# A decoder trunk on eight cores: the gated product of the per-layer embedding goes back to its PSUM bank instead of an SBUF ring buffer

## The chip, the cores and the metric

The kernel runs as one program on the 8 cores of one Trainium2 chip. The prompt group has 8 sequences of 2048 tokens and each core takes one; the sample group has 128 tokens and each core takes 16. There is no traffic between the cores. The time is the device time of the slowest core, in microseconds. Each core has TensorE (PE in the rows) for matrix products into PSUM, VectorE (DVE), ScalarE (ACT) and GpSimd (POOL) for the rest, and DMA queues fed by GpSimd and by SyncE (SP).

## The reference

Two layers are applied to the hidden state `h` (model width 1024), and a final RMSNorm. Cut to what matters here, one layer is:

```
n = rms_norm(h, g_mix);  h = h + concat(A(n), B(n), C(n)) @ w_out      # conv module, pooling mixer, short conv
m = rms_norm(h, g_mlp);  h = h + square(relu(m @ w_up)) @ w_down       # 1024 -> 4096 -> 1024
gate = sigmoid(rms_norm(h, g_ple) @ w_ple_gate)                        # 1024 -> 1024
h = h + gate * (p_i @ w_ple_proj)                                      # 256 -> 1024
```

The last line is the place of the change. The kernel writes the sigmoid as a tanh: `gate * p = 0.5 * (1 + tanh(x/2)) * p`.

## The kernel before, in words

**Layout.** A core's 2064 tokens lie along the free dimension and the channels along the 128 partitions, 8 chunks of 128 channels. `H` (f32, in SBUF) holds the hidden state all the time. The tokens are cut in two segments: the first has two tiles of 512 tokens, the second two tiles of 384 and one of 272. A pass is one layer on one segment, so there are four passes, numbered 0 to 3: layer 0 on both segments, then layer 1 on both.

**Order.** `schedule()` writes one list of steps, and every engine's program goes through that same list and issues its own part of each step. No engine reorders anything. So an engine that waits in one step holds up all its later steps.

**Gate steps.** For each chunk m and tile t of a pass there is one step `("ple", n, m, t)`, 16 in a pass with two tiles and 24 in a pass with three, 80 in all. In one such step TensorE computes the gate projection `pg` (8 matmuls) and the embedding projection `pp` (2 matmuls), each into a PSUM bank of its own; ScalarE writes tanh of `pg` into an SBUF ring buffer `GT` (line 879); VectorE computes (tanh + 1) times `pp` (line 1178) and then adds half of it to `H` (line 1181). Between these two VectorE instructions there is a wait of VectorE on itself. The gate steps of passes 0, 1 and 2 stand in the middle of the mixing part of the next pass, around the two `wm` steps (the pooling mixer's window means: VectorE line 1033, prepared by GpSimd in lines 1231 to 1241). Those of pass 3 stand in `tail_line`, the end of the program: there VectorE also does the normalisation multiplies (line 899), ScalarE the squares for the final norm (line 779) and the roots (lines 789 and 791, with table loads between), and GpSimd scales half of the chunks of the finished tiles (`final`, lines 1279 and 1280).

**Banks.** The 8 PSUM banks `pb` go round in a ring (`bank`, line 498): a new result takes the oldest bank, and TensorE first waits for the event with which that bank was given as free. A sum of squares keeps its bank out of the ring until its root is taken, so the ring is shorter in the tail. With 8 banks in the ring, `pp` of gate step k takes the bank of `pp` of step k-4, and `pg` that of `pg`.

**GT ring.** `rings()` gives the four `GT` buffers out in turn, to the gate steps and to two kinds of steps of the mixing part (`a` and `c`), and notes for each use the event that frees it. ScalarE waits for that event before it writes the buffer again (lines 765 to 769 and 878).

Two names of the rows: `R` is the large SBUF area out of which `GT` and nearly all temporaries are cut, so a row with `R<-R,pb` on line 1178 reads and writes a `GT` buffer; `RS` holds the inverse roots of the norms.

Of the kernel before, what the change touches and what calls it, by code (L numbers as in the profile page):

```python
# [8 lines left out]
ALU = mybir.AluOpType  # L9
# [294 lines left out]
class Builder:  # L304
# [129 lines left out]
    def rings(self):  # L434

        self.gt_of, self.sq_of = {}, {}

        def ring(of, size):
            held = [None] * size

            def put(key, freed_by):
                i = len(of) % size
                of[key] = (i, held[i])
                held[i] = freed_by
            return put

        gt, sq = ring(self.gt_of, NGT), ring(self.sq_of, NSQ)
        seen = {}
        for what, kind, n, m, t in STEPS:
            if what == "a":  # L450
                gt(("glu", n, m, t.idx), ("glu", n, m, t.idx))
            elif what == "c":
                gt(("cc", n, m, t.idx), ("v", n, m, t.idx))
            elif what == "ple":
                gt(("ple", n, m, t.idx), ("h", "ple", n, m, t.idx))
            elif what == "sq":
                k = seen[(kind, n, t.idx)] = seen.get((kind, n, t.idx), 0) + 1
                if self.summed(kind, n):
                    if k > 1:
                        sq((kind, n, m, t.idx), ("ss", kind, n, t.idx) if k == 8 and kind == "mlp" else ("acc", kind, n, m, t.idx))  # L460
                else:
                    sq((kind, n, m, t.idx), ("sum", kind, n, m, t.idx))
# [29 lines left out]
    def pe_program(self):  # L492
        nc, M = self.nc, self.M
# [4 lines left out]
        def bank(key, freed_by, keep=False):  # L498


            b = rest.pop(0)
            if not keep:
                rest.append(b)
            if holder[b] is not None:
                pe.wait_ge(*holder[b])
            holder[b] = freed_by
            self.bank_of[key] = b
            return self.PB[b]

        def weight(name, n, i, visit=0):  # L510

            key = (name, n, i, visit)
            if key not in slots:
                w = slots[key] = len(self.worder)
                self.worder.append(key)
                home = HOMES.get((name, n, i))
                if home is not None:
                    self.wslot[w] = NSLOT + home
                    self.wbefore[w] = homes.get(home)
                    homes[home] = w  # L520
                else:
                    self.wslot[w] = len(ring) % NSLOT
                    self.wbefore[w] = ring[-NSLOT] if len(ring) >= NSLOT else None
                    ring.append(w)
                pe.wait_ge("w%d" % self.wslot[w], w)
            return slots[key]

        def used(i, key):
            self.wdone[i] = key
            self.wstep[i] = here[0]  # L530

        def project(key, freed_by, i, rhs, cols, order=range(8), k0=0):

            pb = bank(key, freed_by)
            order = list(order)
            for at, k in enumerate(order):
                ins = nc.tensor.matmul(pb[:, 0:cols], self.WS[self.wslot[i]][:, k0 + k, :], rhs(k),  # L537
                                       start=(at == 0), stop=(at == len(order) - 1))
            ins.then_inc(*M.inc("mm", *key))
            used(i, key)  # L540
# [154 lines left out]
        def gate(n, m, t):  # L695
            def rows(k):
                pe.wait_ge("n", "ple", n, k, t.idx)
                return (self.NP if n < LAST else self.N)[:, k, t.lo:t.lo + t.w]

            i, ip = weight("w_pg", n, m), weight("w_pp", n, m // 4, 0)  # L700
            project(("pg", n, m, t.idx), ("sg_ple", n, m, t.idx), i, rows, t.w)
            pe.wait_ge("pt_in", n)
            project(("pp", n, m, t.idx), ("gated", n, m, t.idx), ip, lambda k: self.PT[:, k, t.lo:t.lo + t.w], t.w,
                    (0, 1), k0=2 * (m % 4))

        pe.wait_ge("consts")
# [174 lines left out]
    def dve_program(self):  # L881
        nc, M = self.nc, self.M
        dve = Side(M, nc.vector)

        def psum(*key):
            dve.wait_ge("mm", *key)
            return self.PB[self.bank_of[key]]
# [91 lines left out]
        def variance(n):  # L979
            dve.wait_ge("m2", n)  # L980
            nc.vector.scalar_tensor_tensor(self.RSTD, psum("ln_q", n)[:, 0:128], float(D) / DA, self.M2, op0=ALU.mult,
                                           op1=ALU.subtract).then_inc(*M.inc("var", n))
# [127 lines left out]
        for what, kind, n, m, t in STEPS:  # L1110
            l, seg = PASSES[max(n, 0)]
            if what == "xn":
                normed(kind, n, m, t)
            elif what == "nple":
                normed("ple", n, m, t)
            elif what == "fo":
                if kind == "nx":
                    dve.wait_ge(*h_label(kind, n, m, t))
                scaled(kind, n, m, t, self.H[:, m, t.h0:t.h0 + t.w]).then_inc(*M.inc("fo", kind, n, m, t.idx))
            elif what == "diag":  # L1120
                build_diag(l, m)
            elif what == "past":
                past(n, seg)
            elif what == "a":
                glu(n, m, t)
            elif what == "hist":
                history(n, PASSES[n][0], m)
            elif what == "state":
                states(n, l)
            elif what == "wm":  # L1130
                window_means(n, seg, m)
            elif what == "conv":
                conv_out(n, l, m)
            elif what == "keep":
                for j in range(3):
                    dve.wait_ge("gq%d" % j, n)
                nc.vector.tensor_copy(self.GC[:], self.GQ[:, :, 128:132]).then_inc(*M.inc("gc", n))
            elif what == "c":
                gated_x(n, m, t)
            elif what == "stat":  # L1140
                variance(n)
            elif what == "stat_s":
                samples_centred(n)
            elif what == "cent":
                centred(n, m)
            elif what == "nrm":
                normalised(n, m)
            elif what == "gated":
                gated_a(n, m)
            elif what == "gated_s":  # L1150
                samples_gated(n)
            elif what == "pool_s":
                pool_samples(n)
            elif what == "taps":
                taps(n, l, seg, m)
            elif what == "cbm":
                gated_c(n, m, t)
            elif what == "out":
                h = self.H[:, m, t.h0:t.h0 + t.w]
                nc.vector.tensor_tensor(h, h, psum("out", n, m, t.idx)[:, 0:t.w], op=ALU.add).then_inc(*M.inc("h", "out", n, m, t.idx))  # L1160
            elif what == "up":
                pb = psum("up", n, m, t.idx)[:, 0:t.w]
                nc.vector.tensor_scalar(pb, pb, 0.0, None, op0=ALU.max).then_inc(*M.inc("relu", n, m, t.idx))  # L1163
                if n == 1 and t.li == 0 and m in (16, 20, 24):
                    dve.wait_ge("wt_in", 1)
                    build_diag(1, (m - 16) // 4)
            elif what == "hi":
                r = self.root("mlp", n, t)
                pb = psum("down", n, m, t.idx)[:, 0:t.w]
                h = self.H[:, m, t.h0:t.h0 + t.w]  # L1170
                dve.wait_ge("rs", "mlp", n, t.idx)
                chained(nc.vector.tensor_tensor(pb, pb, r, op=ALU.mult))  # L1172
                nc.vector.tensor_tensor(h, h, pb, op=ALU.add).then_inc(*M.inc("h", "down", n, m, t.idx))  # L1173
            elif what == "ple":
                g = self.GT[self.gt_of[("ple", n, m, t.idx)][0]][:, 0:t.w]
                h = self.H[:, m, t.h0:t.h0 + t.w]
                dve.wait_ge("sg_ple", n, m, t.idx)
                nc.vector.scalar_tensor_tensor(g, g, 1.0, psum("pp", n, m, t.idx)[:, 0:t.w], op0=ALU.add, op1=ALU.mult  # L1178
                                               ).then_inc(*M.inc("gated", n, m, t.idx))
                dve.wait_ge("gated", n, m, t.idx)  # L1180
                nc.vector.scalar_tensor_tensor(h, g, 0.5, h, op0=ALU.mult, op1=ALU.add).then_inc(*M.inc("h", "ple", n, m, t.idx))  # L1181

    def pool_program(self):
        nc, M = self.nc, self.M
# [323 lines left out]
```

## Time and profile before

| what | us |
|---|---|
| time, median of 2 runs (lowest, highest) | 1559.98 (1558.85, 1561.11) |
| time of the profiled execution | 1561.75 |
| its span on the slowest core (core 7) | 1560.7 |
| spans of the 8 cores | 1555.6 to 1560.7 |
| TensorE matmul busy | 1477.2 (95%) |
| VectorE busy | 779.4 (50%) |
| ScalarE busy | 570.8 (37%) |
| GpSimd busy | 463.6 (30%) |
| mean granted TensorE clock, by core | 0.986 to 0.989 |
| line 1178, 80 instructions | 46.3, mean 0.579 |
| line 1181, 80 instructions | 54.1, mean 0.676 |

The profiled execution took 1.77 us more than the median of the two runs; 1.05 us of its time lie outside the span. Busy time is not the same as time on the path: what an instruction is worth is read from who waits for it, in the rows below. The gate steps of passes 0, 1 and 2 run at about 407 to 444 us, 784 to 822 us and 1152 to 1188 us of the span, and those of pass 3 from 1500 to 1551 us.

### The profile page before, as it was taken

How to read it: one execution, taken by the hardware profiler on the slowest of the kernel's cores; microseconds unless marked ns; L12 is line 12 of the kernel's file. 1: busy time of each engine (PE TensorE's matmuls, PEld its weight loads, DVE VectorE, ACT ScalarE, POOL GpSimd, SP SyncE). 2: the span in 40 equal slices, each digit the busy share in tenths (PEclk: the TensorE clock that was granted, in tenths of full speed). 3: DMA queues.
4: the chain of work that ended last, by engine and by line, in shares of the span. 5: the costliest groups of instructions: out<-in, count | busy, mean ns of one | idle time of the engine just before them, and what ended most of it. 6: DMA issues, size and time to landing. Idle time of an engine off the chain costs nothing.

```text
span 1560.7 us, 25647 instructions; the slowest of 8 cores (1555.6 to 1560.7 us)
## 1 busy us (share of the span) xinstructions
PE 1477.2 (95%) x8738; PEld 835.6 (54%) x8738; DVE 779.4 (50%) x1318; ACT 570.8 (37%) x1118; POOL 463.6 (30%) x649
## 2 busy tenths in 40 slices
PE   4699999999998999999999899999999899999995
PEld 1354444444564666666566344444456566666663
DVE  6364543423757448522486553341375744433276
ACT  3265553002235754201226555300223575421045
POOL 1425241112420635111422434111252063311205
PEclk9899999999999999999999999999999999999998
DMA  8577555544735555544563655644563545655823
GB/s 183 89 178 140 78 78 81 81 68 75 121 53 102 81 77 69 88 69 67 101 102 63 147 81 76 88 69 68 87 111 62 90 73 81 91 83 99 149 49 110
DMA packets 115421, 142.75 MB, mean 91 GB/s; under 512 B 50560, under 2 KB 57376, under 8 KB 115232
## 3 DMA queue, kind: packets, MB, share of 16 engines
q0 software_dynamic: 58256, 106.08, 45.3%
q1 hardware_dynamic: 57040, 35.04, 8.1%
q8 instruction: 74, 1.21, 0.3%
q14 instruction: 51, 0.42, 0.1%
HBM read 232.13 MB, written 16.95 MB: 160 GB/s over the span
## 4 chain that ended last, share of the span: by engine, by line
PE 84%; DVE 6%; DMA 3%; issue 3%; ACT 2%; SPq 0%; DVEq 0%; ACTq 0%
PE pb L537 48%; PE pb L691 29%; PE pb L550 4%; PE pb L596 2%; PE pb L574 1%; DMA H<-xt 1%; DMA R<-gd 1%; DVE RS L1065 1%; DVE RS L1066 1%; DMA gd<-R 1%; DVE R L1178 1%; DVE H L899 1%; DMA R<-yd 1%; DVE R L1079 0%; PE pb L609 0%
## 5 line engine op out<-in xcount | busy, mean ns | idle before, releaser
L537 PE MATMUL pb<-N,WS 128*128 128x512 bf16 (+2 forms) x3760 | 663.0, 338 | 12.7 <-DVE R L1079 8.5
L537 PEld LDWEIGHTS pb<-N,WS 128*128 128x128 bf16 x3760 | 367.1, 98 | 298.9 <-issue 17.4
L691 PE MATMUL pb<-R,WS 128*128 128x512 bf16 (+2 forms) x2464 | 443.9, 339 | 0.0
L691 PEld LDWEIGHTS pb<-R,WS 128*128 128x128 bf16 x2464 | 240.9, 98 | 192.1 <-issue 1.0
L1163 DVE TENSOR_SCALAR pb<-pb 128x512 f32<-128x512 f32 (+2 forms) x320 | 187.2, 595 | 234.3 <-PE pb L537 213.1
L779 ACT ACTIVATE SQ<-H 128x384 bf16<-128x384 f32 (+2 forms) x260 | 139.9, 541 | 411.0 <-DVE H L1173 380.3
L875 ACT ACTIVATE R<-pb 128x512 bf16<-128x512 f32 (+2 forms) x320 | 162.4, 514 | 235.2 <-DVE pb L1163 234.8
L1172 DVE TENSOR_TENSOR pb<-pb,RS 128x512 f32<-128x512 f32 (+2 forms) x80 | 47.7, 596 | 300.5 <-PE pb L691 300.5
L1271 POOL TENSOR_TENSOR R<-R,SQ 128x384 f32<-128x384 f32 (+4 forms) x130 | 132.4, 1027 | 148.4 <-ACT SQ L779 146.2
L1205 POOL DMA_DIRECT2D WS<-w_down x124 | 65.5, 533 | 370.3 <-PE pb L691 243.2
L537 PE MATMUL pb<-R,WS 128*128 128x512 bf16 (+2 forms) x896 | 168.6, 341 | 0.0
L537 PEld LDWEIGHTS pb<-R,WS 128*128 128x128 bf16 x896 | 87.7, 98 | 71.1
L1205 POOL DMA_DIRECT2D WS<-w_up x128 | 71.2, 556 | 101.8 <-PE pb L537 98.9
L1205 POOL DMA_DIRECT2D WS<-w_in x68 | 36.4, 542 | 205.4 <-PE pb L537 86.5
L1160 DVE TENSOR_TENSOR H<-H,pb 128x512 f32<-128x512 f32 (+2 forms) x80 | 45.1, 582 | 67.3 <-PE pb L537 40.7
L860 ACT ACTIVATE N<-H,PRM 128x512 bf16<-128x512 f32 (+2 forms) x80 | 50.2, 628 | 60.7 <-DVE H L1160 60.5
L879 ACT ACTIVATE R<-pb 128x512 f32<-128x512 f32 (+2 forms) x80 | 40.7, 511 | 74.5 <-PE pb L537 64.7
L574 PE MATMUL pb<-SQ,ONB 128*128 128x512 bf16 (+2 forms) x120 | 42.3, 354 | 24.8 <-ACT SQ L779 23.7
L1178 DVE SCALAR_TENSOR_TENSOR R<-R,pb 128x512 f32<-128x512 f32 (+2 forms) x80 | 46.3, 579 | 28.5 <-ACT R L879 24.7
L1181 DVE SCALAR_TENSOR_TENSOR H<-R,H 128x512 f32<-128x512 f32 (+2 forms) x80 | 54.1, 676 | 8.7 <-DVE R L1178 0.5
L899 DVE SCALAR_TENSOR_TENSOR N<-H,PRM,pb 128x512 bf16<-128x512 f32 (+2 forms) x80 | 46.2, 638 | 13.3 <-ACT pb L791 13.3
L1205 POOL DMA_DIRECT2D WS<-w_out x32 | 16.9, 529 | 119.0 <-PE pb L537 112.6
(143 smaller groups left out, 1104.1 us busy)
## 6 DMA issues: line engine op xcount, KB each, us to landing
WS<-w_up POOLq DMA_DIRECT2D x128, 256.0 KB, 3.9
WS<-w_down POOLq DMA_DIRECT2D x124, 256.0 KB, 4.6
WS<-w_in POOLq DMA_DIRECT2D x68, 256.0 KB, 4.7
WS<-w_out POOLq DMA_DIRECT2D x32, 256.0 KB, 4.8
WS<-w_pg POOLq DMA_DIRECT2D x24, 256.0 KB, 5.2
H<-xt SPq DMA_DIRECT2D x16, 256.0 KB, 13.7
yt<-H SPq DMA_DIRECT2D x16, 256.0 KB, 4.6
gd<-R SPq DMA_DIRECT2D x12, 256.0 KB, 6.4
```

The costliest lines, as they stand in the source:

```text
L537: ins = nc.tensor.matmul(pb[:, 0:cols], self.WS[self.wslot[i]][:, k0 + k, :], rhs(k), start=(at == 0), stop=(at == len(order) - 1))
L550: ins = nc.tensor.matmul(open_[key][:, 0:cols], self.WS[self.wslot[i]][:, k, :], moving, start=(part != "last" and at == 0), stop=end)
L574: ins = nc.tensor.matmul(pb[:, 0:t.w], self.ONB[:], self.SQ[self.sq_of[(kind, n, c, t.idx)][0]][:, 0:t.w], start=(at == 0), stop=(at == 7))
L691: ins = nc.tensor.matmul(pb[:, 0:t.w], self.WS[self.wslot[i]][:, k, :], self.HID[:, kq * 8 + k, t.lo:t.lo + t.w], start=(kq == 0 and k == ...
L779: nc.scalar.activation(q[:, 0:t.w], h, AF.Square).then_inc(*M.inc("sq", kind, n, c, t.idx))
L875: nc.scalar.activation(self.HID[:, m, t.lo:t.lo + t.w], pb[:, 0:t.w], AF.Square).then_inc(*M.inc("hid", n, m, t.idx))
L899: return nc.vector.scalar_tensor_tensor(out, self.H[:, c, t.h0:t.h0 + t.w], self.gain(kind, n, c), self.root(kind, n, t), op0=ALU.mult, op ...
L1163: nc.vector.tensor_scalar(pb, pb, 0.0, None, op0=ALU.max).then_inc(*M.inc("relu", n, m, t.idx))
L1178: nc.vector.scalar_tensor_tensor(g, g, 1.0, psum("pp", n, m, t.idx)[:, 0:t.w], op0=ALU.add, op1=ALU.mult).then_inc(*M.inc("gated", n, m, t ...
L1181: nc.vector.scalar_tensor_tensor(h, g, 0.5, h, op0=ALU.mult, op1=ALU.add).then_inc(*M.inc("h", "ple", n, m, t.idx))
L1205: nc.gpsimd.dma_start(out=self.WS[self.wslot[i]][:, :, :], in_=self.wd[name][PASSES[n][0], at].rearrange("p (k n) -> p k n", k=8)).then_in ...
L1271: nc.gpsimd.tensor_tensor(out, acc, sq, op=ALU.add).then_inc(*M.inc("acc", kind, n, c, t.idx))
```

## The change

The first VectorE instruction of a gate step writes its result into the PSUM bank of `pp`, in place, and no longer into the `GT` buffer; the second one reads it from that bank. With this the two frees change places in time: the `GT` buffer is free after the first instruction (event `gated`), and the bank of `pp` only after the second (event `h`). Everything else, the order of all instructions on all engines too, is as before.

```diff
@@ rings @@
             elif what == "ple":
-                gt(("ple", n, m, t.idx), ("h", "ple", n, m, t.idx))
+                gt(("ple", n, m, t.idx), ("gated", n, m, t.idx))
@@ pe_program, gate @@
             project(("pg", n, m, t.idx), ("sg_ple", n, m, t.idx), i, rows, t.w)
             pe.wait_ge("pt_in", n)
-            project(("pp", n, m, t.idx), ("gated", n, m, t.idx), ip, lambda k: self.PT[:, k, t.lo:t.lo + t.w], t.w,
+            project(("pp", n, m, t.idx), ("h", "ple", n, m, t.idx), ip, lambda k: self.PT[:, k, t.lo:t.lo + t.w], t.w,
                     (0, 1), k0=2 * (m % 4))
@@ dve_program @@
                 dve.wait_ge("sg_ple", n, m, t.idx)
-                nc.vector.scalar_tensor_tensor(g, g, 1.0, psum("pp", n, m, t.idx)[:, 0:t.w], op0=ALU.add, op1=ALU.mult
-                                               ).then_inc(*M.inc("gated", n, m, t.idx))
+                pb = psum("pp", n, m, t.idx)[:, 0:t.w]
+                nc.vector.scalar_tensor_tensor(pb, g, 1.0, pb, op0=ALU.add, op1=ALU.mult).then_inc(*M.inc("gated", n, m, t.idx))
                 dve.wait_ge("gated", n, m, t.idx)
-                nc.vector.scalar_tensor_tensor(h, g, 0.5, h, op0=ALU.mult, op1=ALU.add).then_inc(*M.inc("h", "ple", n, m, t.idx))
+                nc.vector.scalar_tensor_tensor(h, pb, 0.5, h, op0=ALU.mult, op1=ALU.add).then_inc(*M.inc("h", "ple", n, m, t.idx))
```

## Rows read from the trace of the kernel before

**Rows 1.** Page, part 4: the chain that ended last, shares of the span

```profile
PE 84%; DVE 6%; DMA 3%; issue 3%; ACT 2%; SPq 0%; DVEq 0%; ACTq 0%
```

**Rows 2.** DVE lines by form: tiles, shapes, xcount | busy us, mean ns | idle before

```profile
L1181 DVE SCALAR_TENSOR_TENSOR H<-R,H 128x384 f32<-128x384 f32 x32 | 22.0, 689 | 3.4
...
L1172 DVE TENSOR_TENSOR pb<-pb,RS 128x384 f32<-128x384 f32 x32 | 18.1, 566 | 114.6 <-PE pb L691 114.6
L1173 DVE TENSOR_TENSOR H<-H,pb 128x384 f32<-128x384 f32 x32 | 17.7, 554 | 3.3
...
L1178 DVE SCALAR_TENSOR_TENSOR R<-R,pb 128x384 f32<-128x384 f32 x32 | 17.5, 547 | 8.1 <-ACT R L879 4.5 <-PE pb L537 3.2 <-DVE R L1038 0.2
```

**Rows 3.** PE waits: line <- releaser: us in total, times, longest

```profile
PE pb L537 <- DVE R L1178: 1.8, 4, 0.7
```

**Rows 4.** DVE timeline, gate steps of pass 0: start us, us, instruction [idle before]

```profile
438.32 0.69 DVE L1178 SCALAR_TENSOR_TENSOR R<-R,pb 128x512 f32<-128x512 f32 x1 [0.67 <-ACT R L879]
```

**Rows 5.** DVE timeline, gate steps of pass 1

```profile
789.40 1.94 DVE L1181 SCALAR_TENSOR_TENSOR H<-R,H 128x384 f32<-128x384 f32 x1
...
791.91 2.10 DVE L1181 SCALAR_TENSOR_TENSOR H<-R,H 128x384 f32<-128x384 f32 x1
...
801.11 1.27 DVE L1033 SCALAR_TENSOR_TENSOR R<-R,INVW 64x1024 bf16<-64x1024 f32 x1
...
805.03 0.56 DVE L1178 SCALAR_TENSOR_TENSOR R<-R,pb 128x384 f32<-128x384 f32 x1 [0.25 <-DVE R L1038]
```

**Rows 6.** PE timeline, gate steps of pass 1: steps 6, 12 and 13

```profile
792.91 1.46 PE L537 MATMUL pb<-R,WS 128*128 128x384 bf16 x8
794.50 0.48 PE L537 MATMUL pb<-PT,WS 128*128 128x384 bf16 x2
...
802.02 1.46 PE L537 MATMUL pb<-R,WS 128*128 128x384 bf16 x8
803.32 0.49 PE L537 MATMUL pb<-PT,WS 128*128 128x384 bf16 x2
803.64 1.46 PE L537 MATMUL pb<-R,WS 128*128 128x384 bf16 x8
805.73 0.48 PE L537 MATMUL pb<-PT,WS 128*128 128x384 bf16 x2 [0.63 <-DVE R L1178]
```

**Rows 7.** DVE timeline, the tail

```profile
1526.65 1.33 DVE L1181 SCALAR_TENSOR_TENSOR H<-R,H 128x384 f32<-128x384 f32 x1
1527.91 0.93 DVE L899 SCALAR_TENSOR_TENSOR H<-H,PRM,RS 128x384 f32<-128x384 f32 x1
...
1529.41 1.06 DVE L1181 SCALAR_TENSOR_TENSOR H<-R,H 128x384 f32<-128x384 f32 x1
...
1531.04 0.56 DVE L1181 SCALAR_TENSOR_TENSOR H<-R,H 128x384 f32<-128x384 f32 x1
1531.51 1.45 DVE L899 SCALAR_TENSOR_TENSOR H<-H,PRM,RS 128x384 f32<-128x384 f32 x1
...
1546.03 1.03 DVE L1181 SCALAR_TENSOR_TENSOR H<-R,H 128x272 f32<-128x272 f32 x1
1546.98 0.94 DVE L899 SCALAR_TENSOR_TENSOR H<-H,PRM,RS 128x384 f32<-128x384 f32 x1
...
1548.37 1.06 DVE L1181 SCALAR_TENSOR_TENSOR H<-R,H 128x272 f32<-128x272 f32 x1
...
1549.88 0.44 DVE L1181 SCALAR_TENSOR_TENSOR H<-R,H 128x272 f32<-128x272 f32 x1
```

**Rows 8.** POOL timeline, the tail

```profile
1526.58 0.99 POOL L1279 TENSOR_TENSOR H<-H,RS 128x384 f32<-128x384 f32 x1
...
1530.22 1.36 POOL L1280 TENSOR_SCALAR H<-H,PRM 128x384 f32<-128x384 f32 x1 [0.17 <-POOL H L1279]
```

**Rows 9.** ACT timeline, the tail: the second root

```profile
1537.61 0.43 ACT L779 ACTIVATE SQ<-H 128x272 bf16<-128x272 f32 x1 [0.18 <-DVE H L1181]
1538.06 1.28 ACT L789 ACT_TABLE_LOAD   x1
```

## The prediction, made before the changed kernel was run

> **What bounds the kernel now.** I read the page's chain first: 84% of the span is TensorE, 6% VectorE [rows 1]. So a VectorE gain counts only where TensorE waits for VectorE or where the chain leaves TensorE. The change touches only the 80 gate steps, so next come their two VectorE instructions by form [rows 2], who waits for them [rows 3], and the timelines of the gate steps.
>
> In passes 0 and 2 TensorE needs 10 matmuls of 512 columns per step and VectorE is through sooner: it sits idle 0.67 us before each step until ScalarE has the tanh [rows 4]. In pass 1 TensorE lost time twice: `pp` of step 13 started 2.09 us after its `pg` where 1.30 is the rule (step 12: 802.02 to 803.32), and `pp` of step 6 started 1.59 us after [rows 6]. The first is told as a wait of 0.63 us for line 1178; it is one of four such waits, 1.8 us in all [rows 3]. In the tail VectorE works back to back in most stretches, and the chain runs through it to the squares of ScalarE and the next root [rows 9].
>
> **What is slow about line 1181.** With 384 columns it averages 689 ns, and the residual add of line 1173, which has one operand in PSUM and the other in `H`, 554 ns [rows 2]. The mean hides two kinds: undisturbed it takes 0.56 us, but some take 1.94 and 2.10 [rows 5], 1.33 and 1.06 [rows 7]. The long one at 1526.65 began just after a GpSimd instruction (1526.58, 0.99 us) and ended 0.41 us after that one's end at 1527.57 [rows 7, 8]: it was held until GpSimd was through. Line 1178, with one operand in PSUM, was nowhere held, in pass 1 and the tail neither (0.56 and less, its mean is 547 ns) [rows 2, 5]. I take it that what is held is the instruction with two SBUF operands. The Trainium skill (SBUF — State Buffer, § Who interferes with whom) says so too: a VectorE instruction with two SBUF inputs contends with a GpSimd instruction that reads SBUF, one with at most one SBUF input does not. It also says that the lock is held for the whole instruction; the trace disagrees there, since line 1181 at 1531.04 took its plain 0.56 us inside the GpSimd instruction of 1530.22 to 1531.58 [rows 7, 8].
>
> **The change part by part.** After it, line 1181 has one SBUF operand.
>
> 1. *First instruction, now writing PSUM.* No row shows a scalar_tensor_tensor with this output; the nearest is line 1172, PSUM to PSUM with one SBUF operand: 566 ns against 547 for line 1178 [rows 2], so +0.02 us. Bounds: 0 (output place costs nothing) and +0.02. I take +0.02.
> 2. *Second instruction, reading PSUM.* The nearest is line 1173, 554 ns, against 560 undisturbed: -0.005 us, and nothing of the holds is left. Bounds: 554 (the row) and 566 (line 1172). Both together cost +0.015 us a step (bounds -0.006 to +0.025). It counts only in the tail, for the 23 steps or so on the chain: +0.35 us (bounds -0.15 to +0.6). Elsewhere the idle time of [rows 4] covers it.
> 3. *Pass 1.* The two held ones lose 1.94 - 0.56 = 1.38 and 2.10 - 0.56 = 1.54, 2.9 us in all [rows 5]. VectorE then no longer runs late: it catches up with TensorE before step 8. The `pp` of step 8 lies four steps of about 1.4 us ahead of 803.32 [rows 6], so it is done near 798, and step 8 with it near 799. Before, step 8 ended when the window means began, at 801.11 [rows 5]. So the means and step 9 come about 2.1 us earlier: its first instruction at 802.9 instead of 805.03, its second ends at 802.9 + 0.1 + 2 x 0.56 = 804.1. Step 13 now needs the *second* instruction of step 9 (the bank is freed later than before, by 0.1 + 0.56 = 0.66 us); it would ask at 803.64 + 1.30 = 804.94, or 0.3 earlier with the other stall gone, 804.65. So it doesn't wait. Step 6 waited for step 2, which was late by the two holds; it too is free. Both stalls go: 2.09 - 1.30 + 1.59 - 1.30 = 1.08 us [rows 6]. What comes behind is TensorE work (convolution, then projections), so I count it whole: -1.08 us. If the later bank free bites, between 0 and 1.08 is left.
> 4. *Passes 0 and 2.* Nothing: a step lasts about 2.15 us (two instructions of 0.69, the 0.1 between them, 0.67 idle [rows 4]), a bank is asked for again four steps later, and VectorE idles once a step, so the second instruction's 0.79 us more are no matter. What hides it is TensorE's 512-column steps; were they gone, each of the 32 steps could cost up to 0.79.
> 5. *The tail.* VectorE's chain from the step at 1526 to the square that the second root waits for (1537.61, then the table load) [rows 9] holds five kinds of holds. Line 1181: 1.33 - 0.56 = 0.77 and 1.06 - 0.56 = 0.50. Line 899, which keeps two SBUF operands and costs 0.61 undisturbed: 0.93 - 0.61 = 0.32 and 1.45 - 0.61 = 0.84 [rows 7]. These sum to 2.43. Line 899 can still be held, and arrives at other moments. I re-timed it: the first would start at 1527.15, is held until GpSimd's 1527.57 and done at 1528.03, 0.4 late; the second and third fall into the gap between two GpSimd instructions. So 2.43 - 0.4 = 2.0 us is gained. The stretch to the third root: line 1181 gives 1.03 - 0.44 = 0.59 and 1.06 - 0.44 = 0.62; line 899 at 1546.98 lost 0.33 and in the new timing starts at 1546.4 and waits until 1546.75, 0.35 (the undisturbed 0.44 is that of 1549.88) [rows 7]. Gain 1.2 us. ScalarE and TensorE have the tanh and the products of these steps ready 0.3 us or more ahead.
>    Bounds of the tail: 0 (each time gained is lost again at the next line 899) to 2.43 + 1.54 = 4.0. I take 3.2.
> 6. *Later bank frees in the tail.* TensorE's three other waits for line 1178, 1.2 us in all [rows 3], would each grow by 0.66 us. They lie where TensorE is 3 to 4 steps ahead of VectorE, and its next stop is the tanh behind the root. I cost them nothing; without that cover it is 3 x 0.66 = 2.0 us.
> 7. *GT freed earlier.* ScalarE's waits for line 1181 vanish; they stand beside work. Nothing.
>
> **Sum:** -1.08 - 3.2 + 0.35 = -3.9 us. The profiled execution is 1561.75, so 1557.8; the median of the two runs stands 1.77 lower, at 1559.98, so the forecast is 1556.1. All eight cores show the same holds at the same steps, so the slowest one moves like the others.
>
> A rule speaks against the change. The Trainium skill (VectorE: DVE Perf Modes, § The TRN2 errata) gives VectorE 58 cycles of fixed cost from SBUF and 120 from PSUM. By it the second instruction would be 62 cycles dearer, an estimate of 65 ns, and the sum 1.5 us smaller, 1557.6. The trace disagrees: 554 ns with PSUM against 560 without [rows 2, 5].
>
> **The rivals.**
>
> *A, forecast:* holds gone, banks no trouble: 1556.1. For it the rows above. Chance 0.64.
>
> *B, the holds move on:* line 899 takes over what line 1181 loses. For: GpSimd is busy nearly without a gap in these stretches. Against: it needs them to meet at the wrong moments each time. Then pass 1 gives 1.08, the tail 0.6 (a quarter of line 1181's 2.48), less 0.35: -1.3 us, 1558.7. Chance 0.14.
>
> *C, only pass 1 or only the tail pays:* TensorE's gain ahead is lost in a later DMA or chain wait, or the tail's end is set by GpSimd. Pass 1 alone is -1.08 + 0.35: 1559.3; the tail alone 1557.1. Chance 0.1.
>
> *D, slower:* GpSimd also holds an instruction with one SBUF operand when it writes SBUF, or line 1181 by its write. Then its 1.94 and 2.10 stay and now stand before a bank. Place: `pp` of step 5 in pass 1, due about 792.7, would wait for the second instruction of step 1, which ended at 791.91 + 2.10 = 794.01, plus 0.14: 1.5 us; step 13 would wait until 1.2 us after 805.03, another 0.2. That takes 1.7 in place of 1.08, so +0.6; with +0.35 in the tail +1.0: 1561.0. If one of the tail's bank waits is on the chain, 0.66 more. It decides from the point where line 1181 in the presence of GpSimd still takes over 1.3 us, since pass 1 has about 0.8 us of room before step 5. Against: line 1178 writes SBUF as well and was never held. Chance 0.08.
>
> *E, dearer PSUM:* the new forms cost more than their neighbours' rows, by at most some 0.03 us each: 23 x 2 x 0.03 = 1.4 us less gain, 1557.5; in the other passes covered. The page above would have it so; the rows don't. Chance 0.04.
>
> That the change does nothing at all is excluded: operands and waits do change.
>
> **How the numbers follow.** Predicted: 1556.1, the likeliest case. Range 1553.8 to 1559.5: below, the 4.0 of the tail and nothing for point 2 (-5.1 us, 1554.9) and 1.1 us for the scatter of a median of few runs (1558.85 to 1561.11); above it takes in B, C and E. D lies outside, with a little of the scatter. Over 2% means 31 us, about what a measurement of this kernel tells from no change; no case comes near it: within 2% 0.98, faster 0.01, slower 0.01.
>
> **What would show it.** In the changed profile: line 1181 has no duration over 0.71 us and a total near 47 us instead of 54.1; line 1178's successor totals 47 to 48. In pass 1 TensorE's `pg` to `pp` spacing is 1.30 at steps 6 and 13. The stretch from the tail's first held line 1181 (1526.65) to its last line 1181 (1549.88) is some 3 us shorter than its 23.2. Wrong would be: line 1181 at 1 us or more beside GpSimd (D), line 899 longer in sum by what 1181 lost (B), new TensorE waits for line 1181 in pass 1, or a span that didn't shrink though both stretches did (C).

## The result, and the profile after

Some executions of both kernels are slow, with less granted TensorE clock on some cores and up to 17% more time, and are left out here. Over the 25 remaining executions of the changed kernel and 27 of the kernel before, on the same chip, the medians are 1557.18 and 1561.11 us; the ratio is 0.9977, 95% interval 0.9971 to 0.9983: 3.6 us less (2.7 to 4.5). The forecast was 3.9 us less and 1556.1 us. The median is 1.1 us above that, and so is the kernel before above the 1559.98 from which the forecast was counted.

In the profiled execution of the changed kernel two cores (4 and 5) were granted less TensorE clock than the other six, in a stretch between 40 and 200 us of the span, ahead of every gate step. So its slowest core says nothing on the change, and I read core 3. These are the span and the mean granted clock of core 3 and of one of the two:

```profile
core 3: 1553.8 us, clock 0.986
core 4: 1574.2 us, clock 0.968
```

The two VectorE instructions by form (changed kernel, core 3; busy us, mean ns, then the idle time before them). Line 1179 is now the first of the two:

```profile
L1181 DVE SCALAR_TENSOR_TENSOR H<-pb,H 128x384 f32<-128x384 f32 x32 | 17.9, 558 | 3.4
L1179 DVE SCALAR_TENSOR_TENSOR pb<-R,pb 128x384 f32<-128x384 f32 x32 | 17.8, 557 | 10.0 <-ACT R L879 6.3 <-PE pb L537 3.2 <-DVE R L1038 0.2
```

Line 1181 fell from 689 to 558 ns, and the first instruction rose from 547 to 557 ([rows 2] of before). Over all forms line 1181 takes 47.1 us instead of 54.1, and no execution of it is over 0.69 us. In pass 1 of the kernel before, two of them lost 1.4 and 1.5 us [rows 5]; they ended 0.41 and 0.42 us after the ends of these two GpSimd instructions (GpSimd timeline of before, core 7; start us, us, instruction):

```profile
789.14 1.79 POOL L1231 TENSOR_TENSOR R<-R 128x910 f32<-128x910 f32 x1
...
791.76 1.83 POOL L1233 TENSOR_TENSOR R<-R 128x780 f32<-128x780 f32 x1
```

In the changed kernel the same two stand beside the same GpSimd work and aren't held any more (VectorE and GpSimd timelines of core 3):

```profile
786.66 0.56 DVE L1181 SCALAR_TENSOR_TENSOR H<-pb,H 128x384 f32<-128x384 f32 x1
...
787.79 0.56 DVE L1181 SCALAR_TENSOR_TENSOR H<-pb,H 128x384 f32<-128x384 f32 x1
...
786.39 1.79 POOL L1231 TENSOR_TENSOR R<-R 128x910 f32<-128x910 f32 x1
```

And TensorE's `pg` and `pp` of steps 6 and 13 of pass 1 start 1.31 and 1.30 us apart, where it was 1.59 and 2.09 [rows 6] (TensorE timeline of core 3):

```profile
790.15 1.46 PE L537 MATMUL pb<-R,WS 128*128 128x384 bf16 x8
791.46 0.49 PE L537 MATMUL pb<-PT,WS 128*128 128x384 bf16 x2
...
800.60 1.46 PE L537 MATMUL pb<-R,WS 128*128 128x384 bf16 x8
801.90 0.49 PE L537 MATMUL pb<-PT,WS 128*128 128x384 bf16 x2
```

The tail, in the VectorE timeline and below it the GpSimd one (core 3; compare [rows 7, 8]):

```profile
1523.51 0.56 DVE L1181 SCALAR_TENSOR_TENSOR H<-pb,H 128x384 f32<-128x384 f32 x1
1523.98 0.85 DVE L899 SCALAR_TENSOR_TENSOR H<-H,PRM,RS 128x384 f32<-128x384 f32 x1
...
1525.41 0.56 DVE L1181 SCALAR_TENSOR_TENSOR H<-pb,H 128x384 f32<-128x384 f32 x1
...
1527.02 0.61 DVE L899 SCALAR_TENSOR_TENSOR H<-H,PRM,RS 128x384 f32<-128x384 f32 x1
```

```profile
1523.43 0.99 POOL L1279 TENSOR_TENSOR H<-H,RS 128x384 f32<-128x384 f32 x1
...
1527.09 1.66 POOL L1280 TENSOR_SCALAR H<-H,PRM 128x384 f32<-128x384 f32 x1 [0.17 <-POOL H L1279]
```

Line 1181 at 1523.51 begins inside GpSimd's instruction of 1523.43 and takes its plain 0.56; at the same place it took 1.33 before. Line 899, which kept its two SBUF operands, is still held there (0.85 for 0.61), and where it now starts first, it is GpSimd that takes longer: 1.66 where it had 1.36 [rows 8].

One piece got worse. These are a row of TensorE's timeline and one of ScalarE's (core 3); the first is `pg` of step 4 of the tail, the second the table load ahead of the first root after the gate steps began:

```profile
1503.75 1.46 PE L537 MATMUL pb<-N,DG 128*128 128x384 bf16 x8 [0.93 <-DVE H L1181]
```

```profile
1518.38 1.28 ACT L789 ACT_TABLE_LOAD   x1 [0.68 <-PE pb L574]
```

TensorE waits 0.93 us for the second VectorE instruction of step 0, where it waited 0.25 us for the first. It never catches up before the first root, so ScalarE now waits 0.68 us for the sum of squares, which TensorE computes.

For the whole comparison I cut stretches out of the timelines. Between the undisturbed cores of a kernel the first four agree to 0.05 us (with one exception, C of `e9_front`), while the span of one core varies by some 5 us from execution to execution. That makes them far sharper than the times. What is left, *end*, varies more, mostly from 10.2 to 10.7 us:

- *pass 1*: from `pp` of step 0 to the first convolution matmul (TensorE)
- *A*: from the first VectorE instruction of tail step 0 to that of step 11; *B*: from there to that of step 19; *C*: from there to the end of step 23; *end*: what is left of the span.

| kernel | pass 1 | A | B | C | A+B+C | end |
|---|---|---|---|---|---|---|
| before | 35.05 | 19.80 | 16.45 | 7.89 | 44.14 | 10.3 |
| changed | 33.97 | 20.47 | 14.30 | 6.33 | 41.10 | 10.3 |

Two cores of the changed kernel's profile, 6 and 7, are left out of A and B: there TensorE was granted 0.88 of full speed between 1498 and 1545 us (core 3: 0.96), and A was 21.3 to 21.4 and B 15.3. In the eight cores of `e2_tail` below, which has the same tail, A is 20.47 to 20.51 throughout, and the four other kernels with the same later free in the tail's first tile show no such core either, so it is 2 cores of 48. Whether the longer wait at step 4 now and then brings the lower clock with it stays open.

So the change takes 1.08 us out of pass 1, 2.15 out of B and 1.56 out of C, and puts 0.67 into A: 4.1 us less in all, inside the 2.7 to 4.5 of the timed runs.

### The profile page after: what moved, and what is told of

The parts are those of the page before. It is cut to its first block, busy times and chain, and to the rows that moved or that the text cites. A ratio compares the mean times of both kernels' runs of the same rounds, so it can differ in the third digit from the quotient of the medians.

```text
span 1574.2 us, 25598 instructions; the slowest of 8 cores (1552.2 to 1574.2 us)
## 1 busy us (share of the span) xinstructions
PE 1497.3 (95%) x8669; PEld 842.3 (54%) x8738; DVE 772.9 (49%) x1318; ACT 571.3 (36%) x1118; POOL 463.2 (29%) x649
## 4 chain that ended last, share of the span: by engine, by line
PE 88%; DVE 5%; issue 3%; DMA 2%; ACT 2%; DVEq 0%; SPq 0%; ACTq 0%
PE pb L537 50%; PE pb L691 28%; PE pb L550 5%; PE pb L596 2%; PE pb L574 1%; DMA R<-gd 1%; DMA gd<-R 1%; DMA PT<-wt 1%; DVE RS L1066 1%; DVE RS L1065 1%; PE pb L609 0%; DVE R L987 0%; DVE H L899 0%; PE pb L615 0%; DVE pb L1179 0%
## 5 line engine op out<-in xcount | busy, mean ns | idle before, releaser
L537 PE MATMUL pb<-N,WS 128*128 128x384 bf16 (+2 forms) x3727 | 679.3, 344 | 13.2 <-DVE R L1079 6.9
L537 PEld LDWEIGHTS pb<-N,WS 128*128 128x128 bf16 x3760 | 372.0, 99 | 312.0 <-issue 75.7
L1179 DVE SCALAR_TENSOR_TENSOR pb<-R,pb 128x512 f32<-128x512 f32 (+2 forms) x80 | 47.1, 588 | 31.8 <-ACT R L879 27.9
L574 PE MATMUL pb<-SQ,ONB 128*128 128x512 bf16 (+2 forms) x120 | 42.2, 356 | 21.4 <-ACT SQ L779 20.8
L1181 DVE SCALAR_TENSOR_TENSOR H<-pb,H 128x512 f32<-128x512 f32 (+2 forms) x80 | 47.0, 588 | 8.7 <-DVE pb L1179 0.5
```

The source lines that it names most:

```text
L574: ins = nc.tensor.matmul(pb[:, 0:t.w], self.ONB[:], self.SQ[self.sq_of[(kind, n, c, t.idx)][0]][:, 0:t.w], start=(at == 0), stop=(at == 7))
L1179: nc.vector.scalar_tensor_tensor(pb, g, 1.0, pb, op0=ALU.add, op1=ALU.mult).then_inc(*M.inc("gated", n, m, t.idx))
```

## The experiments

My theory: the long executions of line 1181 were holds by GpSimd of a VectorE instruction with two SBUF operands; the change ends them, which pays in pass 1 and, separately, in the tail; and the bank that is freed later costs 0.7 us in A. Rivals: the holds have another cause; one gain hides the other; the 0.7 us come from dearer PSUM instructions.

### Each half alone, the later free alone, and its repair

`e1_inner` uses the bank in passes 0 to 2, `e2_tail` in pass 3, `e3_hybrid` everywhere but in the tail's first tile. All three are the changed kernel with this, and with the condition below:

```diff
                 pb = psum("pp", n, m, t.idx)[:, 0:t.w]
-                nc.vector.scalar_tensor_tensor(pb, g, 1.0, pb, ...)
+                to = pb if in_bank(n, t) else g
+                nc.vector.scalar_tensor_tensor(to, g, 1.0, pb, ...)
...
-                nc.vector.scalar_tensor_tensor(h, pb, 0.5, h, ...)
+                nc.vector.scalar_tensor_tensor(h, to, 0.5, h, ...)
...
+    return n < LAST                    # e1_inner
+    return n == LAST                   # e2_tail
+    return n < LAST or t.li > 0        # e3_hybrid
```

Where `in_bank` is false, the bank is freed after the first instruction and the `GT` buffer after the second, as before. `e4_latefree` is the kernel before with one edit:

```diff
-            project(("pp", n, m, t.idx), ("gated", n, m, t.idx), ip, ...
+            project(("pp", n, m, t.idx), ("h", "ple", n, m, t.idx), ip, ...
```

**e1_inner.** 

> Only the gate steps of passes 0, 1 and 2 use the bank; the tail is as before. Theory (two separate gains, one in pass 1 and one in the tail): 1.08 us less than before, ratio 0.9993, and PE's pg-to-pp spacing 1.30 at steps 6 and 13 of pass 1. Rival (one gain only, the tail's): ratio 1.0000. Rival (inner stalls cost nothing because a DMA or a chain wait behind absorbs them): the spacings are mended, the span isn't shorter.

**e2_tail.** 

> Only the gate steps of pass 3 (the tail) use the bank. Theory: the tail gains 2.1 us between the held steps and the second root, 1.5 us to the third, and loses 0.7 us ahead of the first root to the later bank free, so 3.0 us less, ratio 0.9981; with e1 it adds up to the whole change. Rival (the two parts interact, one hides the other): the two ratios don't multiply to the 0.9977 of the whole.

**e3_hybrid.** 

> As the change, but the first tile of pass 3 (the tail's steps 0 to 7) keeps the SBUF form and frees its bank after the first instruction. Theory (the 0.7 us lost ahead of the tail's first root come from the bank that is freed later): the lost time comes back, 0.7 us less than the change, ratio to before 0.9972 to 0.9973; PE's wait at step 4 of the tail is 0.25 us again instead of 0.93, and ACT's wait for the sum ahead of the first root (0.68 us) is gone. Rival (the 0.7 us come from the two instructions themselves being dearer with PSUM, 11 steps by 0.06): no more than half of it comes back, since steps 8 to 10 keep the PSUM form, and ACT's wait stays.

**e4_latefree.** 

> The two VectorE instructions as before (product in SBUF), but the bank of pp is given free only after the second one, in all passes: the later free alone. Theory (a held second instruction in front of a bank is what the change would cost without its relief): PE stalls at step 5 of pass 1 by about 1.5 us and at step 13 by some 0.2, in place of 1.08 in all before, so 0.6 us more there; in the tail another 0.7 ahead of the first root: 1.3 us slower than before, ratio 1.0008, up to 2 us if a further bank wait of the tail lies on the chain. Rival (banks are never short): ratio 1.0000 and no new PE wait.

| kernel | pass 1 | A | B | C | ratio to before (95%) |
|---|---|---|---|---|---|
| e1_inner | 33.97 | 19.80 | 16.45 | 7.90 | 1.0011 (0.9986 to 1.0035) |
| e2_tail | 35.05 | 20.48 | 14.28 | 6.34 | 0.9981 (0.9969 to 0.9992) |
| e3_hybrid | 33.97 | 19.80 | 14.28 | 6.34 | 0.9974 (0.9963 to 0.9985) |
| e4_latefree | 35.72 | 20.47 | 16.44 | 7.90 | 1.0003 (0.9991 to 1.0015) |

The stretches add up to 0.02 us: each half brings its own part of the change and leaves the other as before. The timed ratios of `e1_inner` and `e4_latefree` can't tell 1 us from nothing, and I don't lean on them. So for the tail's gain the timed runs agree, and for the 1.08 us of pass 1 only the stretch shows it; that nothing behind it takes the time back isn't shown by the times.

`e4_latefree` gives the price of the later free by itself: +0.67 in pass 1 and +0.67 in A, together the 1.3 us expected. In pass 1 it is a stall at step 5, where the second instruction of step 1 is held. TensorE timeline of `e4_latefree`, core 3:

```profile
793.18 0.39 PE L537 MATMUL pb<-PT,WS 128*128 128x272 bf16 x2 [1.25 <-DVE H L1181]
```

`e3_hybrid` takes the 0.67 us of A back and keeps all the rest, so it was the bank of the first steps and not the price of the instructions: steps 8 to 10 have the PSUM form there too, and A is 19.80 as before. Its row for `pg` of step 4 (TensorE timeline, core 3; line 1185 is its first VectorE instruction) has the 0.25 us again:

```profile
1508.76 1.46 PE L542 MATMUL pb<-N,DG 128*128 128x384 bf16 x8 [0.25 <-DVE R L1185]
```

### Is it GpSimd?

`e5_load_before` and `e6_load_after` are the two kernels with more GpSimd work beside the gate steps of passes 0 and 2:

```diff
+            elif what == "ple" and n in (0, 2):
+                pool.wait_ge("halves")
+                pool.wait_ge("sg_ple", n, m, t.idx)
+                for _ in range(2):
+                    chained(nc.gpsimd.tensor_tensor(self.XS, self.PRM[:, 0:240], self.PRM[:, 0:240], op=ALU.add))
```

`e7_nofinal_before` and `e8_nofinal_after` take GpSimd out of the tail:

```diff
-                slow = (1, 3, 5, 7) if k < len(gates) else (1, 5)
+                slow = ()
```

**e5_load_before.** 

> The kernel before, with two more GpSimd additions (128x240 f32, SBUF to SBUF, their result unused) at each of the 32 gate steps of passes 0 and 2, started together with line 1178. Theory (GpSimd holds a VectorE instruction with two SBUF operands and no other): line 1181 with 512 columns, 0.69 us undisturbed in nearly all steps before, is held in most of the 32 steps by 0.2 to 0.8 us; line 1178 stays at 0.69. Rival (the long ones in pass 1 have another cause, as the window means' data or a DMA): no such spread, line 1181 stays at 0.69 in 28 of 32.

**e6_load_after.** 

> The changed kernel with the same two GpSimd additions at each gate step of passes 0 and 2. Theory: neither of the two VectorE instructions is held, both stay at 0.69 to 0.70 us in all 32 steps, with one SBUF operand each though both stand beside GpSimd, and line 1181 writes SBUF. Rival (an SBUF write or a single SBUF operand is held too, only rarely): both spread beyond 0.75 us.

The forms with 512 columns, all of them in these passes: the first two rows are `e5_load_before`, the other two `e6_load_after` (core 3; the lines are shifted by one).

```profile
L1182 DVE SCALAR_TENSOR_TENSOR H<-R,H 128x512 f32<-128x512 f32 x32 | 27.6, 864 | 3.4
...
L1179 DVE SCALAR_TENSOR_TENSOR R<-R,pb 128x512 f32<-128x512 f32 x32 | 21.9, 684 | 13.5 <-ACT R L880 13.0 <-DVE R L1034 0.5
```

```profile
L1180 DVE SCALAR_TENSOR_TENSOR pb<-R,pb 128x512 f32<-128x512 f32 x32 | 22.2, 695 | 17.5 <-ACT R L880 17.0 <-DVE R L1034 0.5
L1182 DVE SCALAR_TENSOR_TENSOR H<-pb,H 128x512 f32<-128x512 f32 x32 | 22.1, 692 | 3.4
```

With two SBUF operands the second instruction rose from a mean of 742 ns (kernel before, same core) to 864: 16 of the 32 took over 0.75 us, in the kernel before 4. That is half of them and not "most"; several of the others started just ahead of a GpSimd instruction (420.57 against 420.60 us) or in its last 0.15 us, and took 0.69 or 0.70. With one SBUF operand none of the 64 was over 0.70 us, though 46 of them ran at least in part beside one of the added GpSimd instructions. So the load decides, and only for the form with two SBUF operands; a write to SBUF doesn't matter. Both kernels became longer: in one profile each the slowest core is at 1577.2 and 1572.1 us. On core 3 TensorE now waits 10.6 and 4.9 us for GpSimd's line 1254, which it never waited for before; how much of the rest is due to the holds stays open. In pass 1 itself GpSimd's work was not taken away; there the cause rests on the ends of the held instructions and on this experiment.

`e5_load_before` shows one thing more. Its tail is the code of the kernel before, and yet B is 15.86 us on all eight cores where it was 16.45: one GpSimd instruction (line 1280 of before) starts 0.3 us later after its predecessor, the first line 899 slips ahead of it and takes 0.60 us instead of 0.93, and the holds behind it fall otherwise. So what the holds cost in the kernel before also depends on how the two engines happen to meet. With one SBUF operand in line 1181, B is 14.26 to 14.30 in every kernel with GpSimd's share as before.

**e7_nofinal_before.** 

> The kernel before, with GpSimd's share of the final scaling in the tail (lines 1279 and 1280) given to VectorE. Theory (the tail's holds are GpSimd's): line 1181 of the tail is never over 0.57 us, the one at step 11 too, which took 1.33; line 899 is at 0.61. The span is longer all the same, as VectorE has 10 more instructions of 0.5 us. The holds of pass 1 (1.94 and 2.10) stay. Rival (the tail's holds come from VectorE's own order or from the output DMAs): long ones stay in the tail.

**e8_nofinal_after.** 

> The changed kernel with GpSimd's share of the final scaling given to VectorE. Theory (all the tail's gain is relief from GpSimd): against the same edit on the kernel before, the stretches from step 11 to 19 and from 19 to the end of step 23 are equal to 0.2 us, and the one from step 0 to step 11 is 0.7 us longer (the later bank free), so the change would make the tail 0.7 us longer; pass 1 still gains its 1.08. Rival (reading PSUM is quicker in itself): the two stretches are shorter here too.

| kernel | A | B | C | end | A to end |
|---|---|---|---|---|---|
| before | 19.80 | 16.45 | 7.89 | 10.3 | 54.4 |
| e7_nofinal_before | 19.80 | 15.60 | 6.68 | 9.4 | 51.5 |
| changed | 20.47 | 14.30 | 6.33 | 10.3 | 51.4 |
| e8_nofinal_after | 20.48 | 15.63 | 6.70 | 9.3 | 52.1 |
| e3_hybrid | 19.80 | 14.28 | 6.34 | 10.3 | 50.7 |

Without GpSimd no instruction of the tail is held. The VectorE timeline of `e7_nofinal_before`, core 3, from step 11 on, with its two SBUF operands in every row but that of line 1178:

```profile
1520.74 0.56 DVE L1178 SCALAR_TENSOR_TENSOR R<-R,pb 128x384 f32<-128x384 f32 x1 [3.87 <-ACT R L879]
1521.40 0.56 DVE L1181 SCALAR_TENSOR_TENSOR H<-R,H 128x384 f32<-128x384 f32 x1
1521.88 0.61 DVE L899 SCALAR_TENSOR_TENSOR H<-H,PRM,RS 128x384 f32<-128x384 f32 x1
```

And without GpSimd the change is worth nothing in B and C (15.63 against 15.60, 6.70 against 6.68) and costs its 0.68 in A. That excludes that PSUM is quicker in itself. It also gives the true price of the two new forms: 0.05 us over the 13 steps of B and C, 0.004 us a step.

My expectation that `e7_nofinal_before` would be longer was wrong. Its tail is 2.9 us *shorter* than before: GpSimd's help with the final scaling cost VectorE more in holds than the 10 instructions that it took away. (The single execution of each, 1558.41 against 1561.57 us, points the same way but lies within the scatter.) In the changed kernel GpSimd's help pays for the first time, 51.4 against 52.1. It pays in B and C alone: *end* is still 1.0 us longer with it, since there VectorE needs 4.14 us for 6 instructions of line 899 beside GpSimd, and 3.39 for all 8 without. A kernel that gives GpSimd no share of the last tile was not run.

### A version that is better than both, and a try for more

`e10_hybrid_again` is `e3_hybrid` once more, `e11_after_again` the changed kernel, and `e9_front` is `e3_hybrid` with other chunks for GpSimd, all three on one chip:

```diff
-                slow = (1, 3, 5, 7) if k < len(gates) else (1, 5)
+                slow = (0, 1, 2, 3) if k < len(gates) else (1, 5)
```

**e9_front.** 

> As e3_hybrid, and GpSimd takes the first four chunks of each finished tile of the tail's final scaling (0, 1, 2, 3), in place of 1, 3, 5, 7; VectorE takes 4 to 7. The same work for each engine. Theory (VectorE's chain from a root to the last square ahead of the next one is the tail's path, and its line 899 instructions there are held by GpSimd): VectorE's steps 11 to 17 lose one instruction of line 899 and the hold of another, 0.8 us, steps 19 to 23 lose two of them with their holds (1.14 and 0.77 us), 1.7 us; 2.5 us less than e3_hybrid, ratio to before 0.9957. Rival (GpSimd gets in its own way, its first chunks are done later and the last output DMAs end the span): the stretches are shorter, but the piece from step 23's end to the end of the span grows by as much.

**e10_hybrid_again.** 

> e3_hybrid once more, on the same chip as e9_front, so that the two can be set side by side. Theory: ratio to before 0.9972 to 0.9974, and e9_front 2.5 us below it.

**e11_after_again.** 

> The changed kernel itself on the same chip as the two others. Theory: ratio to before 0.9977, 0.7 us above e10_hybrid_again.

| kernel | A | B | C | end | ratio to before (95%) |
|---|---|---|---|---|---|
| e11_after_again | 20.5 | 14.28 | 6.33 | 10.3 | 0.9979 (0.9967 to 0.9991) |
| e10_hybrid_again | 19.80 | 14.28 | 6.34 | 10.4 | 0.9963 (0.9950 to 0.9977) |
| e9_front | 19.80 | 13.98 | 4.9 to 5.7 | 10.2 to 11.6 | 0.9967 (0.9955 to 0.9978) |

`e3_hybrid` beats the kernel before on both chips on which it ran (0.9974 and 0.9963). Against the changed kernel its stretches say 0.67 us in every undisturbed core; the timed ratios point the same way, but their intervals overlap. `e9_front` shortened B by 0.3 us (0.8 expected) and C by 1.1 to 1.4 (1.7 expected; 0.6 on one core), and `end` grew by 0.6 to 1.2 on seven of the eight cores. Part of the rival came true, but not by GpSimd's chunks: the last VectorE and GpSimd instructions end as long after step 23 as in `e3_hybrid` (7.6 to 7.7 and 7.3 to 7.5 us), and the growth lies behind them, where only output DMAs are left: 3.4 to 4.0 us on these seven cores against 2.6 to 2.8. In `e9_front` VectorE scales four chunks of the middle tile after step 23, so their outputs leave just ahead of the last tile's; that this is the reason was not tested. Some 0.8 us are left in the stretches, and the times don't show them.

## Why the prediction was right or wrong, point by point

- **What is slow about line 1181**: right. Its mean is that of its undisturbed executions, and `e5` to `e8` show GpSimd as the cause, each from another side.
- **Points 1 and 2, the new forms**: the sign was right, the size was not. A step became 0.004 us dearer where I took 0.015; over the steps on the chain that is below 0.1 us in place of 0.35. The first instruction rose by 10 ns where line 1172 had suggested 19, and from one start to the next even that hardly shows.
- **Point 3, pass 1**: right, 1.08 us by the stretch, with no wait for the later free.
- **Point 4, passes 0 and 2**: right. TensorE has no wait for either instruction there, and `e6_load_after` keeps it so under load.
- **Point 5, the tail**: right in mechanism, 0.5 us too small: 2.15 for 2.0 in B and 1.56 for 1.2 in C. The re-timing of line 899 placed the holds rightly and sized them wrongly. I took the time from its start to the end of GpSimd's instruction as the loss, 0.4 and 0.35 us. But a held instruction ends 0.41 us after GpSimd's where alone it takes 0.61, so the loss is 0.2 us less than that time: by the times of the prediction itself (1527.15 + 0.61 = 1527.76, done at 1528.03) 0.27 at the first. The runs showed 0.24 there and 0.16 in C, and none at the others of B. In C I had left the first line 899 as it was (1.35 us), and it too became shorter (1.14). These three terms, 0.16, 0.19 and 0.21 us, less the 0.05 of the forms, are the whole difference of 0.5.
- **Point 6, the later free in the tail: the step that failed.** I costed it at nothing, because TensorE was 3 to 4 steps ahead and its next stop was the tanh behind a root. In B that cover holds: in `e4_latefree` TensorE waits there three times for the second instruction (0.69, 0.54 and 0.16 us), and B is 16.44 as before. At step 4 it doesn't. There VectorE had only begun, so TensorE was *stopped by* the ring. A wait of 0.25 us became one of 0.93, and TensorE, whose steps take 1.79 us there against VectorE's 1.54 by their timelines, had no room to win it back. What the path needs next is not a tanh behind the root but the sum of squares that TensorE gives to the root itself, and ScalarE waits 0.68 us for it. `e4_latefree` shows the 0.67 alone, `e3_hybrid` takes them back. The row for it was at hand: it was one of the four waits for line 1178 [rows 3], and I gave all of them the same cover without asking what each wait held up.
- **Point 7**: the waits of ScalarE for the `GT` buffer didn't vanish: ScalarE now waits for line 1179, 6.5 us in 6 waits, where it waited 9.7 us in 7 for line 1181. No stretch shows a cost.
- **The sum** came to 3.9 for 4.1 in the stretches and 3.6 in the times. That it is so near is partly luck, because errors of opposite sign cancel: 0.67 us of cost left out in A, against 0.5 too little gain in B and C and 0.3 too much for the forms.
- **The rivals**: B (the holds move on to line 899) didn't happen: line 899 lost less than before, 0.24 us against 1.16 in B, and 0.53 and 0.16 against 0.74 and 0.33 in C; part of the holds moved to GpSimd, whose lines 1280 grew to 1.66 us without lengthening B. D's mechanism, the bank behind a held second instruction, is real: `e4_latefree` shows it in pass 1, +0.67 us (the other 0.67, in A, stand behind an instruction that isn't held). It was avoided because the same edit removes the hold. E fell with `e8_nofinal_after`: the Trainium skill's rule (VectorE: DVE Perf Modes, § The TRN2 errata) of 62 cycles more for a PSUM source, by which I had put the forecast 1.5 us higher, doesn't hold for these forms: 558 ns with one operand in PSUM, 0.56 us without. Its rule on contention (SBUF — State Buffer, § Who interferes with whom) held in `e6_load_after`: with one SBUF input none of the 46 instructions beside GpSimd's took longer.

## What to carry to other kernels

Read the longest execution of a group beside its mean: where an element-wise VectorE instruction with two SBUF operands now and then takes two to four times as long, look whether GpSimd is running, and move one operand to the PSUM bank that is there anyway. A buffer that is then held longer costs nothing where a ring has slack, and up to its whole delay where somebody waits for the ring already. So go through the waits that exist, one by one, and ask of each what comes next on the path behind it, before you count the later free as hidden: here two such waits cost nothing and one cost 0.67 us. And ask of work given to GpSimd what it costs the engine beside it: here the help was a loss of 2.9 us until most of the holds were gone.

## What the runs showed of the hardware that I had not expected

- A GpSimd tensor_scalar (line 1280) holds a VectorE instruction only for a part of its time, and is itself lengthened: 1.24 us alone, 1.36 with one such VectorE instruction beside it, 1.66 where line 899 had started first. The tensor_tensor of line 1279 takes 0.99 us and holds to its end; where line 1181 of the kernel before had started 0.1 us ahead of it, it took 1.20.
- Being held costs less than the time until GpSimd's instruction ends: with 384 columns a held instruction ended 0.41 to 0.42 us after it, where the whole takes 0.56 (line 1181) or 0.61 us (line 899) alone. The last 0.15 to 0.2 us of a GpSimd instruction therefore cost nothing.
- Writing the product to PSUM instead of SBUF costs 10 ns at 384 columns (557 for 547) and next to nothing, 0.004 us a step, in a chain of such instructions.
- Stretches between two events of a timeline mostly repeat to 0.05 us between cores and kernels with the same code there, where the whole time scatters by several microseconds; a change of 0.7 us could be placed with them, and the timed runs here didn't resolve it. B of `e5_load_before` (15.86 for 16.45) warns that a stretch with holds in it can shift by 0.6 us without an edit of its own.
